# One expert at a time in the first mixture: one-hot columns as the stationary operand, and a second product that turns the rows

## The chip, the cores and the metric

The kernel runs on one core of a Trainium2 chip. The metric is the device time of one execution in microseconds (us), as the median of repeated runs. Engines are named as the profile names them: PE (TensorE), DVE (VectorE), ACT (ScalarE), POOL (GpSimd) and SP (SyncE, which here only issues DMAs).

## What is computed

Two transformer blocks on 256 tokens of 1024 features, all in float32. The change touches only the first block's mixture of experts. It has 32 experts; each token goes to two of them:

```
h = layer_norm(x) * (1 + sc2) + sh2
comb[token, expert] = group probability * softmax over the two best experts (else 0)
y[token] = sum over its experts e of
           comb[token, e] * ((silu(h[token] @ w1[e]) * (h[token] @ w3[e])) @ w2[e])
x = layer_norm(ALPHA * x + (1 + g2) * y) * ln2_g + ln2_b
```

w1[e] and w3[e] are 1024 x 512, w2[e] is 512 x 1024. Each is 2,097,152 bytes, one tile of the kernel. So the mixture reads 96 tiles, three for each expert.

## The kernel before

Every engine has one program of its own; they meet in semaphores. The order is written out by hand. After the router, a flag tells whether no expert has more than 32 tokens (CAP1). It is so for these inputs, and only that branch (`compact_experts` on PE and what belongs to it) runs. The other branch (`all_experts`) stays in the program.

**Data.** `h2` holds the normed tokens, 128 on the partitions by two halves t, before scale and shift. `onep1[:, t, 32 * e + slot]` is 1 where the token of the partition takes that slot of expert e; `gatep1` is the same times the token's weight. `XE1` holds the gathered, transposed and scaled tokens of four experts: feature 8p + k at partition p, block k, and 32 columns for each expert.

**PE, for each group of four experts** (`gather`, line 1744): 16 matmuls. The stationary operand is `h2[:, t, k::KC]` (128 x 128, every 8th feature), the moving one the one-hot columns of the four experts (128). The result fills PSUM banks 2 and 3. ACT (`gathered`, line 1053) and DVE (line 2574) each move four of the eight blocks to `XE1` with scale and shift; PE waits for both.

**PE, for each expert.** `up_compact` (line 1701): 16 matmuls, in four rounds of four column groups of 32 columns; stationary are the expert's 32 columns of `XE1`, moving are w1 and w3 with 512 columns. A semaphore `up_full` says that both tiles are read. DVE and ACT make silu(a) * b of it (`hidden1`, `silu1`). `down_compact` (line 1715): transposes of the gates (copied by POOL, `gather1`) and of the hidden rows, a wait for ACT's copy of them (`turned_out`), eight matmuls with w2 in four column groups into bank 2, `down1_full`; then a wait for DVE's multiplication by 1 + g2 (`gained`, `ye1_out`); then four matmuls that add the expert's result, weighted by the gates, to the sums in banks 4 to 7 (`down_done`).

**The order on PE**: gather of experts 0 to 3; up 0; up 1; eight products that put ALPHA * x into the sums (line 1761); down 0; up 2; down 1; up 3; down 2; then seven times a loop over four experts: gather; up(e), down(e - 1), four times; last down 31. An fp32 matmul stands as two instructions in the profile (16 matmuls are x32, with x32 weight loads); a transpose is one.

**The DMA stream.** SP issues the 96 tiles in the fixed order (expert, kind; kinds 0 and 1 are w1 and w3, kind 2 is w2): (0,0) (0,1) (1,0) (1,1) (0,2) (2,0) (2,1) (1,2) (3,0) (3,1) (2,2) ... so that, from number 3 on, number 3e is the second up tile of expert e, and (31,1) is number 93. There are six ring slots of one tile, and two other places that are used once. Ahead of each issue SP waits until the tile that held the slot has been read (`given_back`, line 601): an up tile when `up_full` of its expert has come, a down tile when `down_done` has. In the first two rounds that means:

```
tiles  8, 9     after up-projection of expert 0
tiles 10, 11    after that of expert 1
tile  12        after that of expert 2
tile  13        after down of expert 1
tiles 14, 15    after up-projection of expert 3
tile  16        after down of expert 2
tiles 17, 18    after up-projection of expert 4, and so on, two experts ahead
```

SP is in order: a tile that may not be issued yet holds back those behind it.

Another place matters for a price. In the second block, `advance` (line 2036) multiplies 64 x 64 stationary blocks with 32 columns, alternating between the upper half of the rows into the upper half of the output's partitions and the lower into the lower; its helper `product` is line 1918 and its target is given by `lane` (line 1998), which keeps both halves in one PSUM bank.

Of the kernel before, what the change touches and what calls it, by code (L numbers as in the profile page):

```python
# [23 lines left out]
P = 128  # L24
# [29 lines left out]
def constants():  # L54
    t = np.arange(P)
    same = (t[:, None] // CHUNK) == (t[None, :] // CHUNK)
    return pack({
        "ident": np.eye(P),
        "upto": same & (t[:, None] <= t[None, :]),
        "scan": np.tile((np.arange(T) % CHUNK != 0), (P, 1)),  # L60
        "seen": (t[:, None] + P * np.arange(TT)[None, :]) >= 31,
        "chunk": t[:, None] // CHUNK == np.arange(NC4)[None, :],
        "mhalf": np.full((P, 1), -0.5),
        "eps_conv": np.full((P, 1), 1e-5),
        "eps_group": np.full((P, 1), 64e-5),
        "fold": (t[:, None] % 32 == np.arange(30)[None, :]),
        "gkey": np.tile(4 - np.arange(4), (P, 1)),
        "ekey": np.tile(NE1 - np.arange(NE1), (P, 1)),
    })
# [57 lines left out]
def build(nc, A, out):  # L127
    with ExitStack() as ctx:
# [285 lines left out]
        XE1 = v3(arena(6)[:, 0:1024], KC)  # L414
        YE1, gain1 = arena(6)[:, 1024:1536], arena(6)[:, 1536:2048]
# [140 lines left out]
        def _(sp):  # L556
# [44 lines left out]
            def given_back(at, i=None):  # L601

                e, kind = order[at]
                if kind < 2:
                    sp.wait_ge(S("up_full"), 4 * (e + 1) if i is None else i * 16 + 4 * (e + 1))
                else:
                    sp.wait_ge(S("down_done"), e + 1 if i is None else i * 4 + (e + 1))
# [75 lines left out]
        def _(pool):  # L683
# [81 lines left out]
            def gather1(turn, at):  # L765
# [3 lines left out]
                if late or at > 0:  # L769
                    pool.wait_ge(S("turned1"), turn + at)  # L770
                for t in range(TT):
                    ins = nc.gpsimd.tensor_copy(gateR[:, t], mid(gatep1[:, t, cols], 4))  # L772
# [3 lines left out]
            with pool.If(fits > 0):  # L776
                pool.wait_ge(S("spread_ready"), 2)
                gather1(0, 0)
                gather1(0, 1)
                with pool.Fori(0, (NE1 - 2) // 2) as i:  # L780
                    gather1(i * 2, 2)
                    gather1(i * 2, 3)
# [79 lines left out]
        def _(act):  # L862
# [186 lines left out]
            with act.If(fits > 0):  # L1049
# [22 lines left out]
                gathered(1)  # L1072
                silu1(0, 0)
                for at in range(3):
                    turned_out(0, at)
                    silu1(0, at + 1)
# [203 lines left out]
        def _(pe):  # L1280
# [405 lines left out]
            def down(turn, at, pos):  # L1686
# [12 lines left out]
                ins.then_inc(S("down_done"), 1)  # L1699

# [14 lines left out]
            def down_compact(turn, at, pos):  # L1715
# [19 lines left out]
                ins.then_inc(S("down1_full"), 1)  # L1735
                pe.wait_ge(S("ye1_out"), turn + (at + 1))
# [7 lines left out]
            def gather(g):  # L1744

                cols = slice(0, P) if isinstance(g, int) else bass.ds(g * P, P)
                for k in range(KC):
                    for t in range(TT):
                        ins = mm(ps[:, 1024 + 128 * k:1152 + 128 * k], h2[:, t, k::KC], onep1[:, t, cols], t == 0,
                                 t == TT - 1)  # L1750
                ins.then_inc(S("comb1_full"), 1)

            def compact_experts():

                gather(0)
                pe.wait_ge(S("xe1_ready"), 2)
                up_compact(0, 0, 0)
# [6 lines left out]
                down_compact(0, 0, 4)  # L1764
                up_compact(0, 2, 5)
                down_compact(0, 1, 7)
                up_compact(0, 3, 8)
                down_compact(0, 2, 10)
# [423 lines left out]
        def _(dve):  # L2192
# [379 lines left out]
            with dve.If(fits > 0):  # L2572

                def gathered(g):

                    dve.wait_ge(S("comb1_full"), g)
                    for k in range(4, 8):
                        ins = ts(XE1[:, k, :], ps[:, 1024 + 128 * k:1152 + 128 * k], modc2[:, 8 + k:9 + k],
                                 modc2[:, k:k + 1], ALU.mult, ALU.add)
                    ins.then_inc(S("xe1_ready"), 1)  # L2580
# [16 lines left out]
                gathered(1)  # L2597
# [8 lines left out]
                for at in range(3):  # L2606
                    hidden1(0, at + 1)
                    gained(0, at)
                with dve.Fori(0, NE1 // 4 - 1) as i:
                    gathered(i + 2)  # L2610
                    for at in range(4):
                        hidden1(i * 4, 4 + at)
# [350 lines left out]
```

## Time and profile before

| | us |
|---|---|
| median of 3 runs | 1710.84 |
| lowest and highest | 1710.21, 1716.12 |
| span of the profiled execution (first to last instruction) | 1704.4 |
| median less that span | 6.4 |
| PE, DVE, ACT, POOL busy in the span | 1342.9, 406.4, 278.5, 123.3 |
| DMA traffic | 513.64 MB |
| the first mixture: first matmul to last | 520.85 to 980.2 |

The total of the profiled execution itself is not listed beside its span; the median stands for it. The page divides the span in 40 slices of 42.6 us with one digit for each engine: its busy share in tenths. The line PEclk is the granted TensorE clock in tenths of full speed; DMA and GB/s are the share and rate of the core's 16 DMA engines. The chain of work that ended last is read from step to step: each piece has its start, its length and what it was. Idle time of an engine costs nothing while another sets the pace.

### The profile page before, as it was taken

The numbers are of one execution on the slowest core, as the hardware profiler recorded it, in microseconds if no ns is written. First come the engines' busy times: TensorE is split into PE (matmuls) and PEld (weight loads), VectorE is DVE, ScalarE is ACT, GpSimd is POOL, SyncE is SP. The second block draws the span as 40 slices with busy tenths as digits, with TensorE's granted clock in tenths as the row PEclk, the third lists the DMA queues.
The fourth block names the chain that finished last, engine by engine and source line by source line (L and its number), as shares of the span: only waits on it lengthen the run. The fifth ranks groups of instructions, "written<-read, shape, count | busy, mean of one in ns | idle before, by whom it ended". The sixth has DMA issues, their size and how long they took to land.

```text
span 1704.4 us, 25705 instructions
## 1 busy us (share of the span) xinstructions
PE 1342.9 (79%) x11061; PEld 785.8 (46%) x11061; DVE 406.4 (24%) x841; ACT 278.5 (16%) x635; POOL 123.3 (7%) x234
## 2 busy tenths in 40 slices
PE   4999989899997887877787779776876666665755
PEld 1855877677763332333233268576542311311311
DVE  2012134522164222211221244554420000000001
ACT  1101213551011110110010123321120100100100
POOL 4000013000010000000000004112000000000000
PEclk8999989999999999989998989977988878887887
DMA  9775382458356999999999791300859999999997
GB/s 349 157 276 183 104 295 81 158 196 290 127 222 281 395 429 427 428 429 429 428 430 428 330 328 49 91 4 3 331 217 427 427 429 430 427 429 428 428 429 307
DMA packets 87771, 513.64 MB, mean 301 GB/s; under 512 B 9977, under 2 KB 14362, under 8 KB 63122
## 3 DMA queue, kind: packets, MB, share of 16 engines
q1 hardware_dynamic: 83874, 503.49, 72.8%
q0 software_dynamic: 3824, 9.08, 2.3%
q8 instruction: 57, 0.93, 0.2%
q14 instruction: 16, 0.13, 0.0%
HBM read 507.66 MB, written 3.15 MB: 300 GB/s over the span
## 4 chain that ended last, share of the span: by engine, by line
PE 56%; DMA 31%; DVE 4%; issue 4%; ACT 3%; POOL 1%; SPq 1%; another core or an unknown queue 0%; DVEq 0%; ACTq 0%; POOLq 0%
PE ps L1311 47%; DMA arena<-in_w_e_down 18%; DMA ring<-in_exp_w 8%; PE ps L1918 4%; DMA ring<-in_w_e_up 2%; PE ps L1740 2%; DMA ring<-in_ada_w 1%; DVE arena L2595 1%; PE ps L1724 1%; ACT arena L1070 1%; ACT arena L1057 1%; DMA arena<-in_causal 1%; PE ps L1355 0%; SPq L582 0%; PE ps L1721 0%
## 5 line engine op out<-in xcount | busy, mean ns | idle before, releaser
L1311 PE MATMUL ps<-ring,arena 128*32 128x512 f32 (+4 forms) x1876 | 263.7, 641 | 96.1 <-DMA ring<-in_exp_w 33.9
L1311 PE MATMUL ps<-hTs,ring 128*128 128x256 f32 (+2 forms) x1120 | 247.7, 383 | 2.3 <-DMA ring<-in_w_in 1.8
L1311 PE MATMUL ps<-ring,hTs 128*32 128x512 f32 (+3 forms) x1056 | 217.6, 573 | 14.5 <-ACT hTs L1263 5.7
L1311 PEld LDWEIGHTS ps<-hTs,ring 128*128 128x128 f32 (+2 forms) x1120 | 211.6, 189 | 37.4 <-DMA ring<-in_w_in 2.2
L1311 PE MATMUL ps<-arena,vv 128*32 128x512 f32 (+2 forms) x624 | 107.8, 752 | 115.5 <-DMA arena<-in_w_e_down 106.4
L1311 PEld LDWEIGHTS ps<-ring,arena 128*32 128x32 f32 (+1 forms) x1876 | 81.0, 127 | 238.7 <-issue 199.7
L1311 PE MATMUL ps<-arena 128*128 (+6 forms) x608 | 144.4, 405 | 9.7 <-issue 4.4
L1311 PEld LDWEIGHTS ps<-ring,hTs 128*32 128x32 f32 (+1 forms) x1056 | 86.5, 134 | 116.9 <-issue 97.1
L1311 PEld LDWEIGHTS ps<-arena 128*128 128x128 f32 (+2 forms) x608 | 120.8, 278 | 30.6 <-issue 22.7
L1311 PEld LDWEIGHTS ps<-arena,vv 128*32 128x32 f32 (+2 forms) x624 | 30.9, 146 | 176.9 <-issue 121.7
L2914 DVE TENSOR_TENSOR vv<-vv,ps 64x512 f32<-64x512 f32 x16 | 11.0, 690 | 329.2 <-ACT vv L1268 329.2
L1740 PE MATMUL ps<-arena 64*128 64x512 f32 x256 | 63.6, 615 | 26.0 <-DVE arena L2595 26.0
L2586 DVE COPY hTs<-ps 64x512 f32<-64x512 f32 x32 | 22.2, 693 | 223.6 <-PE ps L1311 223.6
L1311 PE MATMUL ps<-arena,ring 128*128 128x256 f32 (+2 forms) x320 | 68.7, 380 | 1.9 <-issue 1.2
L1070 ACT COPY arena<-ps 128x512 f32<-128x512 f32 x32 | 18.8, 586 | 308.3 <-PE ps L1724 308.3
L1311 PEld LDWEIGHTS ps<-arena,ring 128*128 128x128 f32 (+1 forms) x320 | 59.1, 190 | 10.9 <-issue 3.2
L1311 PE MATMUL ps<-arena,hTs 128*32 128x512 f32 x256 | 57.9, 594 | 0.0
L1740 PEld LDWEIGHTS ps<-arena 64*128 64x128 f32 x256 | 22.0, 186 | 70.2 <-DVE arena L2595 55.1
L772 POOL COPY arena<-arena 128x128 f32 (+1 forms) x64 | 17.0, 296 | 456.4 <-PE ps L1724 429.9
L2186 PE MATMUL ps<-hTs,vv 64*128 64x512 f32 x128 | 31.8, 615 | 11.3 <-ACT hTs L1273 11.3
L1273 ACT COPY hTs<-ps 128x512 f32<-128x512 f32 x16 | 9.4, 586 | 191.1 <-PE ps L1311 191.1
L901 ACT ACTIVATE arena<-ps,colv 128x256 f32<-128x256 f32 x48 | 20.2, 471 | 118.0 <-PE ps L1311 118.0
(464 smaller groups left out, 1171.9 us busy)
## 6 DMA issues: line engine op xcount, KB each, us to landing
ring<-in_exp_w SPq DMA_DIRECT2D x94, 2048.0 KB, 18.5
arena<-in_w_e_down SPq DMA_DIRECT2D x32, 2048.0 KB, 25.6
ring<-in_w_e_gate SPq DMA_DIRECT2D x24, 2048.0 KB, 29.8
ring<-in_w_e_up SPq DMA_DIRECT2D x24, 2048.0 KB, 36.0
ring<-in_w_in SPq DMA_DIRECT2D x22, 2048.0 KB, 15.0
ring<-in_ada_w SPq DMA_DIRECT2D x12, 2048.0 KB, 17.2
arena<-in_w_e_up SPq DMA_DIRECT2D x8, 2048.0 KB, 34.3
arena<-in_w_e_gate SPq DMA_DIRECT2D x8, 2048.0 KB, 33.9
```

The lines of the kernel that those rows point to most:

```text
L772: ins = nc.gpsimd.tensor_copy(gateR[:, t], mid(gatep1[:, t, cols], 4))
L901: ins = nc.scalar.activation(dst[:, 2 * j + i, :], v3(bank(job), 2)[:, i, :], func, bias=col(0, stack_col + 2 * j + i))
L1057: ins = nc.scalar.activation(XE1[:, k, :], ps[:, 1024 + 128 * k:1152 + 128 * k], ACT.Identity, bias=modc2[:, k:k + 1], scale=modc2[:, 8 + ...
L1070: nc.scalar.copy(HT1, ps[:, m * 512:m * 512 + 512]).then_inc(S("hidT1_ready"), 1)
L1311: return nc.tensor.matmul(o, lhsT, rhs, start=start, stop=stop)
L1724: ins = nc.tensor.transpose(u[:, 32 * c:32 * c + 32], hid1[:, c::4], ident[0:32, 0:32])
L1740: ins = nc.tensor.matmul(ps[:, b * 512:b * 512 + 512], HT1[r, 256 + t * P:256 + (t + 1) * P], YE1[r, :], start=False, stop=True, skip_grou ...
L1918: return nc.tensor.matmul(o, lhsT, rhs, start=start, stop=True, skip_group_check=True)
L2186: ins = nc.tensor.matmul(ps[:, b * 512:b * 512 + 512], HT2[r, 256 + t * P:256 + (t + 1) * P], YE[r, :], start=False, stop=True, skip_group ...
L2586: cp(part1, u[64:128]).then_inc(S("part_ready"), 1)
L2595: tt(YE1, ps[:, 1024:1536], gain1, ALU.mult).then_inc(S("ye1_out"), 1)
L2914: tt(hid2, hid2, ps[64:128, (j % 2) * 512:(j % 2) * 512 + 512], ALU.mult).then_inc(S("hid2_ready"), 1)
```

## The change

Instead of gathering four experts at once, each expert is gathered on its own, in two products.

`pick` takes the expert's 32 one-hot columns as the stationary operand and streams the tokens through, 512 features at a time: four matmuls, one in each column group of the array (two halves of the features by two halves of the tokens), into PSUM bank 3. ACT copies the result to SBUF (`rows1`). `place_rows` then turns it: for each of the eight k, `rows1[r, k::KC]` (64 x 64) is stationary and a stacked identity `pick` (64 x 32) is moving, for the upper and for the lower 64 partitions; the product also adds the two token halves. DVE scales and shifts the result into `XE1` in two dependent operations, for one expert (128 x 256) in place of four blocks of 128 x 128; ACT has no part in that any more.

Late one-hot columns are copied by POOL to a fixed buffer, since in a loop they would be addressed by a register. `down_compact` is split: `turn_compact` (to `down1_full`) and `combine` (from `ye1_out`). PE's order becomes, for each expert e from 2 on: pick(e), combine(e - 2), place_rows(e), wait for `xe1_ready`, up(e), turn(e - 1). The down tile is handed back at `down1_full`, not at `down_done`. In the diff, what is repeated for the static and the looped part is left out.

```diff
-                    sp.wait_ge(S("down_done"), e + 1 if i is None else i * 4 + (e + 1))
+                    sp.wait_ge(S("down1_full"), e + 1 if i is None else i * 4 + (e + 1))
...
-            def gather1(turn, at):
+            def gather1(turn, at, ahead=True):
...
+                if ahead:
+                    n = CAP1 * (at + 1)
+                    nxt = bass.ds(turn * CAP1 + n, CAP1) if late else slice(n, n + CAP1)
+                    nc.gpsimd.tensor_copy(onehot1[:, (at + 1) % 2], onep1[:, :, nxt]).then_inc(S("onehot1_ready"), 1)
...
-                def gathered(g):
-
-                    act.wait_ge(S("comb1_full"), g)
-                    for k in range(4):
-                        ins = nc.scalar.activation(XE1[:, k, :], ps[:, 1024 + 128 * k:1152 + 128 * k], ACT.Identity,
-                                                   bias=modc2[:, k:k + 1], scale=modc2[:, 8 + k:9 + k])
-                    ins.then_inc(S("xe1_ready"), 1)
+                def picked(turn, at):
+
+                    act.wait_ge(S("picked1"), turn + (at + 1))
+                    nc.scalar.copy(rows1, ps[:, 1536:2048]).then_inc(S("rows1_out"), 1)
...
                 with act.Fori(0, NE1 // 4 - 1) as i:
-                    gathered(i + 2)
                     for at in range(4):
+                        picked(i * 4, 4 + at)
                         turned_out(i * 4, 3 + at)
                         silu1(i * 4, 4 + at)
...
-            def gather(g):
-
-                cols = slice(0, P) if isinstance(g, int) else bass.ds(g * P, P)
+            def pick(turn, at):
+
+                late = not isinstance(turn, int)
+                if late:
+                    pe.wait_ge(S("onehot1_ready"), turn + (at - 3))
+                for half in range(2):
+                    for t in range(TT):
+                        q = 2 * half + t
+                        one = onehot1[:, at % 2, t, :] if late else onep1[:, t, CAP1 * at:CAP1 * at + CAP1]
+                        ins = mm(ps[32 * q:32 * q + 32, 1536:2048], one,
+                                 h2[:, t, 512 * half:512 * half + 512])
+                ins.then_inc(S("picked1"), 1)
+
+            def place_rows(turn, at):
+
+                pe.wait_ge(S("rows1_out"), turn + (at + 1))
+                pe.sem_inc(S("level_begun"), 1)
                 for k in range(KC):
-                    for t in range(TT):
-                        ins = mm(ps[:, 1024 + 128 * k:1152 + 128 * k], h2[:, t, k::KC], onep1[:, t, cols], t == 0,
-                                 t == TT - 1)
+                    for half in range(2):
+                        r = slice(64 * half, 64 * half + 64)
+                        ins = mm(ps[r, 1536 + CAP1 * k:1536 + CAP1 * k + CAP1], rows1[r, k::KC], C("pick")[r])
                 ins.then_inc(S("comb1_full"), 1)
...
-                gather(0)
+                pick(0, 0)
+                place_rows(0, 0)
+                pe.wait_ge(S("xe1_ready"), 1)
+                up_compact(0, 0, 0)
+                pick(0, 1)
+                place_rows(0, 1)
                 pe.wait_ge(S("xe1_ready"), 2)
-                up_compact(0, 0, 0)
                 up_compact(0, 1, 2)
...
                 with pe.Fori(0, NE1 // 4 - 1) as i:
-                    gather(i + 1)
-                    pe.wait_ge(S("xe1_ready"), i * 2 + 4)
                     for m in range(4):
+                        pick(i * 4, 4 + m)
+                        combine(i * 4, 2 + m)
+                        place_rows(i * 4, 4 + m)
+                        pe.wait_ge(S("xe1_ready"), i * 4 + (5 + m))
                         up_compact(i * 4, 4 + m, 11 + 3 * m)
-                        down_compact(i * 4, 3 + m, 13 + 3 * m)
-                down_compact(0, NE1 - 1, 3 * NE1 - 1)
+                        turn_compact(i * 4, 3 + m, 13 + 3 * m)
+                combine(0, NE1 - 2)
+                turn_compact(0, NE1 - 1, 3 * NE1 - 1)
+                combine(0, NE1 - 1)
...
-                def gathered(g):
-
-                    dve.wait_ge(S("comb1_full"), g)
-                    for k in range(4, 8):
-                        ins = ts(XE1[:, k, :], ps[:, 1024 + 128 * k:1152 + 128 * k], modc2[:, 8 + k:9 + k],
-                                 modc2[:, k:k + 1], ALU.mult, ALU.add)
-                    ins.then_inc(S("xe1_ready"), 1)
+                def picked(turn, at):
+
+                    xe = XE1[:, :, CAP1 * (at % 4):CAP1 * (at % 4) + CAP1]
+                    dve.wait_ge(S("comb1_full"), turn + (at + 1))
+                    tt(xe, v3(ps[:, 1536:1792], KC), last(modc2[:, 8:16], CAP1), ALU.mult).then_inc(S("scaled1"), 1)
+                    dve.wait_ge(S("scaled1"), turn + (at + 1))
+                    tt(xe, xe, last(modc2[:, 0:8], CAP1), ALU.add).then_inc(S("xe1_ready"), 1)
```

## Rows read from the trace of the kernel before

**Rows 1.** The page: span, then PE clock and DMA share in 40 slices.
```profile
span 1704.4 us, 25705 instructions
PEclk8999989999999999989998989977988878887887
DMA  9775382458356999999999791300859999999997
```

**Rows 2.** By stretches: length, busy PE, PEld, DVE, ACT, POOL, then clock, DMA share, GB/s.
```profile
580.00:590.00 10.00, 8.51 (x66) 2.80 (x62) 2.75 (x4) 1.14 (x2) 0.53 (x2) 1.00 0.75 292
592.00:650.00 58.00, 47.25 (x300) 20.79 (x300) 14.25 (x24) 7.20 (x14) 2.66 (x10) 0.94 1.01 429
890.00:962.00 72.00, 53.90 (x338) 22.51 (x330) 15.09 (x24) 7.19 (x14) 2.67 (x10) 0.93 1.01 428
```

**Rows 3.** Waits in 600 to 962 us: total, times, longest.
```profile
PE ps L1311 <- DMA ring<-in_exp_w: 29.2, 10, 4.7
```

**Rows 4.** The chain that ended last, the stage's end: start us, us, what.
```profile
942.16 20.22 DMA ring<-in_exp_w
962.51 4.91 PE ps L1311 x32
```

**Rows 5.** SP in order of time: start us, us; tiles 8 and 9, 14 and 15, 17 and 18.
```profile
534.06 0.81 SPq L598 DMA_DIRECT2D ring<-in_exp_w  x2
560.84 0.81 SPq L598 DMA_DIRECT2D ring<-in_exp_w  x2
581.75 0.80 SPq L598 DMA_DIRECT2D ring<-in_exp_w  x2
```

**Rows 6.** The same chain, the stage's start: gather, up 0 and 1, products on x.
```profile
520.85 7.93 PE ps L1311 x32
...
530.36 7.07 PE ps L1311 x64
537.43 3.63 PE ps L1761 x8
```

**Rows 7.** The same chain, one expert without a gather, up to the next up-projection.
```profile
547.28 3.57 PE ps L1311 x32
551.85 0.59 ACT arena L1070
552.48 1.97 PE ps L1311 x16
554.48 0.70 DVE arena L2595
555.22 1.99 PE ps L1740 x8
557.21 3.57 PE ps L1311 x32
```

**Rows 8.** The same chain: the second gather, and the up-projection behind it.
```profile
567.14 7.83 PE ps L1311 x32
576.76 4.93 PE ps L1311 x32
```

**Rows 9.** Weight loads of one gather; PE in order of time in the second block.
```profile
L1311 PEld LDWEIGHTS ps<-arena 128*128 128x128 f32 x32 | 7.7, 334 | 0.8 <-issue 0.8
...
1149.65 0.54 PE L1918 MATMUL ps<-vv,ring 64*64 64x64 f32 x12
1150.02 0.49 PE L1918 MATMUL ps<-ring,vv 64*64 64x32 f32 x12
1150.35 0.54 PE L1918 MATMUL ps<-vv,ring 64*64 64x64 f32 x12
```

**Rows 10.** Groups by line: count, busy us, mean ns, idle time before them.
```profile
L2311 DVE TENSOR_TENSOR vv<-ps,brow 128x256 f32<-128x256 f32 x4 | 1.7, 424 | 14.2 <-PE ps L1311 14.2
...
L772 POOL COPY arena<-arena 128x128 f32 (+1 forms) x64 | 17.0, 296 | 456.4 <-PE ps L1724 429.9
```

**Rows 11.** A stretch at the stage's start, as rows 2.
```profile
521.00:524.00 3.00, 3.00 (x13) 3.00 (x14) 1.04 (x1) 0.00 (x0) 0.52 (x2) 0.50 0.99 423
```

More of the change, by code:

```diff
@@ L68, in constants @@
         "ekey": np.tile(NE1 - np.arange(NE1), (P, 1)),
+        "pick": (t[:, None] % CHUNK == np.arange(CHUNK)[None, :]),
     })
@@ L414, in build @@
         XE1 = v3(arena(6)[:, 0:1024], KC)
+        rows1 = brow[:, 1024:1536]
+        onehot1 = v4(hTs[:, 128:256], 2, TT)
         YE1, gain1 = arena(6)[:, 1024:1536], arena(6)[:, 1536:2048]
@@ L777, in _ @@
                 pool.wait_ge(S("spread_ready"), 2)
[L778 to L782, printed above, removed]
+                for at in range(3):
+                    gather1(0, at, False)
+                gather1(0, 3)
+                with pool.Fori(0, (NE1 - 6) // 2) as i:
+                    gather1(i * 2, 4)
+                    gather1(i * 2, 5)
+                gather1(0, NE1 - 2)
+                gather1(0, NE1 - 1, False)
             pool.wait_ge(S("down_done"), NE1)
@@ L1070, in turned_out @@
                     nc.scalar.copy(HT1, ps[:, m * 512:m * 512 + 512]).then_inc(S("hidT1_ready"), 1)
-                gathered(1)
+                picked(0, 0)
+                picked(0, 1)
                 silu1(0, 0)
-                for at in range(3):
-                    turned_out(0, at)
-                    silu1(0, at + 1)
+                turned_out(0, 0)
+                silu1(0, 1)
+                for at in range(2, 4):
+                    picked(0, at)
+                    turned_out(0, at - 1)
+                    silu1(0, at)
                 with act.Fori(0, NE1 // 4 - 1) as i:
-                    gathered(i + 2)
                     for at in range(4):
+                        picked(i * 4, 4 + at)
                         turned_out(i * 4, 3 + at)
@@ L1699, in down @@
                 ins.then_inc(S("down_done"), 1)
+                pe.wait_ge(S("down_done"), turn + (at + 1))
+                pe.sem_inc(S("down1_full"), 1)
             def up_compact(turn, at, pos):
@@ L1713, in up_compact, with turn_compact @@
                 ins.then_inc(S("up_full"), 4)
-            def down_compact(turn, at, pos):
+            def turn_compact(turn, at, pos):
                 u = ps[:, (at % 2) * 512:(at % 2) * 512 + 512]
@@ L1735, in down_compact, with combine @@
                 ins.then_inc(S("down1_full"), 1)
+            def combine(turn, at):
                 pe.wait_ge(S("ye1_out"), turn + (at + 1))
@@ L1763, in compact_experts @@
                                      stop=True, skip_group_check=True)
[L1764 to L1768, printed above, removed]
+                turn_compact(0, 0, 4)
+                for at, pos in ((2, 5), (3, 8)):
+                    pick(0, at)
+                    combine(0, at - 2)
+                    place_rows(0, at)
+                    pe.wait_ge(S("xe1_ready"), at + 1)
+                    up_compact(0, at, pos)
+                    turn_compact(0, at - 1, pos + 2)
                 with pe.Fori(0, NE1 // 4 - 1) as i:
-                    gather(i + 1)
-                    pe.wait_ge(S("xe1_ready"), i * 2 + 4)
                     for m in range(4):
+                        pick(i * 4, 4 + m)
+                        combine(i * 4, 2 + m)
+                        place_rows(i * 4, 4 + m)
+                        pe.wait_ge(S("xe1_ready"), i * 4 + (5 + m))
                         up_compact(i * 4, 4 + m, 11 + 3 * m)
-                        down_compact(i * 4, 3 + m, 13 + 3 * m)
-                down_compact(0, NE1 - 1, 3 * NE1 - 1)
+                        turn_compact(i * 4, 3 + m, 13 + 3 * m)
+                combine(0, NE1 - 2)
+                turn_compact(0, NE1 - 1, 3 * NE1 - 1)
+                combine(0, NE1 - 1)
             def all_experts():
@@ L2595, in gained @@
                     tt(YE1, ps[:, 1024:1536], gain1, ALU.mult).then_inc(S("ye1_out"), 1)
-                gathered(1)
+                picked(0, 0)
+                picked(0, 1)
                 all_out(dve, "g2b", 2)
@@ L2605, in _ @@
                 hidden1(0, 0)
-                for at in range(3):
-                    hidden1(0, at + 1)
-                    gained(0, at)
+                hidden1(0, 1)
+                gained(0, 0)
+                for at in range(2, 4):
+                    picked(0, at)
+                    hidden1(0, at)
+                    gained(0, at - 1)
                 with dve.Fori(0, NE1 // 4 - 1) as i:
-                    gathered(i + 2)
                     for at in range(4):
+                        picked(i * 4, 4 + at)
                         hidden1(i * 4, 4 + at)
```

## The prediction

> **What bounds the kernel now.** I began with the page [rows 1]: DMA stands at 9 tenths in slices 15 to 22, and the table by stretches [rows 2] puts the first mixture there: from 592 to 962 us its 16 DMA engines are fully busy at 428 to 429 GB/s while PE works 47 us of 58 and 54 of 72. A tile of 2.097 MB at 428.5 GB/s is 4.89 us, an expert (three tiles) 14.68 us. The waits [rows 3] show the same from PE's side: in 600 to 962 us it waits 29.2 us for expert tiles. The chain [rows 4] ends the stage with a DMA: the last up-projection begins at 962.51, when its tile lands, and the mixture is over 17.7 us later. So inside the stage nothing that PE does counts, as long as it keeps up. What counts is when the DMA stream becomes unbroken. That is set in the ramp: SP hands out a slot only when PE has read it [rows 5]. Tiles 8 and 9 go out at 534.06, tiles 14 and 15 at 560.84, tiles 17 and 18 at 581.75, each pair right after an up-projection (U0, U3, U4; Un is the end of expert n's). The last gap lies ahead of 17: 292 GB/s in 580 to 590 [rows 2]. From 581.75 to 962.5 the stream carries 77 tiles (17 to 93) in 380.75 us without a gap. The last gap alone decides: of all issues in the ramp, the latest "issue plus the tiles still to come" wins.
>
> **The change, part by part.**
>
> *Gather out.* Before, four experts are gathered at once: 7.9 us of matmuls, and the next matmul at 530.36 [rows 6, 8], so 9.5 us ahead of expert 0 and 9.5/4 = 2.4 us per expert after it. One expert without it takes 557.21 - 547.28 = 9.93 us [rows 7]: up 3.57, transposes 0.98, ACT's copy with its way 0.65, down 1.97, DVE's gain with its way 0.75, combine 1.99. Together 12.3 us.
>
> *Pick in.* Four matmuls with 512 columns in four column groups are one of the four rounds of an up-projection (3.57/4 = 0.9 us) [rows 7]. They go where PE sat idle for the gain (0.75), so the combine starts about 0.2 us later. For experts 0 and 1 nothing hides them: 1.05 each, and 2.0 for the first at the clock of 0.50 that PE has there [rows 11].
>
> *ACT's copy of the rows* is the size of its other copy, 0.59 us, 0.66 with its way [rows 7]. In the loop it runs under the 1.99 us combine: nothing; without that cover it is 0.66.
>
> *Place in*: 16 matmuls, 32 weight loads, 64 columns with a stride of 8. Two rows bound it. Contiguous 64x64 loads in the two diagonal quarters run 24 in 0.70 us (1149.65 to 1150.35) [rows 9], 29 ns each: 32 are 0.93, about 1.1 us with the drain. The gather's loads, 128 columns at that stride, come every 238 ns (32 in 7.7 us) [rows 9]; half as many columns, 119 ns. If the quarters load side by side, 16 pairs are 1.9, 2.1 us with the drain; one after the other, 3.8, 4.0 us. I take 2.1: stride from the gather, pairing from the contiguous row.
>
> The Trainium skill, TensorE: Matmul & The Clock Gate, section LDWEIGHTS, prices a load by its columns alone, 107 ns for 128. The gather's 238 ns do not agree; by the page's rule place would be about 1.1 us.
>
> *DVE's scale and shift*: two dependent operations of 128x256. A tensor-tensor of that size out of PSUM takes 0.424 [rows 10]; two, with hand-overs of about 0.07 each, are 1.05 us, wholly exposed, since PE waits for xe1_ready ahead of the up-projection. Its floor is 0.85. Queued behind that wait are the up-projection and then the transposes.
>
> *GpSimd's one-hot copy* follows the wait it already had, and is of the size of its gate copies, 0.3 us; its idle time ahead of 64 such copies is 456 us [rows 10], so nothing. *SP's wait* on down1_full instead of down_done hands back a down slot some 2.7 us (0.75 + 1.99) earlier; before, these came behind other queued tiles, so nothing.
>
> *Per expert*, at full clock: 9.93 + 0.2 + 2.1 + 1.05 = 13.3 us against 12.3, so PE loses 1.0 per expert, still under 14.68.
>
> *The ramp.* PE starts at 520.85 at half clock. Pick 2.0, copy 0.66, place 2.1, DVE 1.05: 526.7. The up-projection at 4.9, as one after an idle time [rows 4] (3.57 at the full clock, 7.1 at the half): U0 = 531.6, 2.5 earlier than now. Expert 1: 1.05 + 0.66 + 2.1 + 1.05 + 3.57 = 8.4: U1 = 540.0 (now 537.4). The eight products on x, 3.63 [rows 6], turn and down 3.6, pick 0.95, combine 1.99, place 2.1, DVE 1.05, up 3.57: U2 = 556.9 (now 550.9). One cycle on: U3 = 570.2 (now 560.8), U4 = 583.5 (now 581.7).
>
> *The stream.* From 17 on 380.75 us are needed, 4.89 more for each earlier tile. Tile 8: 531.6 + 424.8 = 956.4. Tile 12: 556.9 + 405.2 = 962.1. Tile 14: 570.2 + 395.4 = 965.6. Tile 17: 583.5 + 380.75 = 964.2. The latest wins: 965.6 against 962.5 now, **3.1 us later**. The 17.7 us after it hold the same work in the same order. What follows starts from the end of the mixture and moves with it. The span becomes 1704.4 + 3.1 = 1707.5; the median of the runs, 1710.84, lies 6.4 above that span, so 1714.
>
> So the early start is real but is not kept: it fills the gap ahead of tile 8 and opens ones ahead of tiles 12 and 14, since each of experts 1 to 3 pays its own place and DVE step where one gather had paid for all four.
>
> **The rivals.**
>
> *PE becomes the bound* (slower). The up-projection of 31 can start at U3 + 28 cycles - 3.57. That passes 965.6 from a cycle of 14.25 us on. The 13.3 hold at full clock, but the granted clock in this stage is 0.93 to 0.94 [rows 2]. What PE really used before was 14.68 less its waits, 29.2/25 = 1.17: 13.5, so 1.2 above the 12.3 of the rows. If the lost clock stays as it is, the cycle is 14.5: 0.2 x 28 = 5 to 7 us more, 1719 to 1721; five more up-projections as slow as 4.93, at 1.4 us each, make 1728. For it: the clock fell to 0.5 after the gather with its idle time (the up-projection at 576.76 took 4.93) [rows 8], and now a place and an idle microsecond stand ahead of every up-projection. Against: gaps of 0.65 and 0.75 left the clock full [rows 7], and one half of the old losses followed DMA waits, which shrink as PE falls behind.
>
> *Place runs one quarter after the other* (slower by much). 4.0 us instead of 2.1: cycle 15.2, U3 = 570.2 + 4 x 1.9 = 577.8, the last up-projection at 577.8 + 28 x 15.2 - 3.57 = 999.8: 37 us later, 1748. Against: the 29 ns rows are of `advance`, whose `lane` (line 1998) puts both halves into one bank too.
> The Trainium skill, TensorEngine Tiling (Array Packing), Gotcha 1: PSUM Pressure, says that different row tiles can't access one PSUM bank at the same time, which is just this case. By it the time would be 1748; the 29 ns do not agree.
>
> *Place is cheap.* At 1.1 us the cycle is 12.3 and U3 = 566.2; tile 14 ends at 961.6, tile 17 (578.5) at 959.3: 0.9 us earlier, 1710.
>
> *The early start is kept in full* (faster by more than 0.5%). This needs every issue after tile 8 to keep pace with U0: tile 14 would have to go out before 558.5, 2.3 us ahead of now, with two more cycles of at least 12.3 behind U1. I see no room for it.
>
> *It does nothing*: the gaps that it fills and those that it opens are equal, 1711. The numbers of tiles 12 to 17 lie within 4 us of each other, so this merges with the forecast.
>
> **How the numbers follow.** Forecast (the ramp decides, 1709 to 1718 with the uncertain clock of the first experts) 0.52; PE bound 0.31 (1717 to 1728); serial place 0.09; cheap place 0.05; early start kept 0.03. Half a per cent, 8.6 us, is about what a measurement here can tell from no change. Within it: the forecast, cheap place and 0.05 of PE bound, 0.62; slower: the other 0.26 of PE bound and serial place, 0.35; faster 0.03. The likeliest is 1714. The range goes from 1707 (cheap place, U0 at full clock, and the runs' own spread) to 1734, between PE bound and serial place.
>
> **What would show it.** Tiles 8 and 9 issued at 530 to 533, 14 and 15 at 568 to 573; gaps in the DMA rows near 552 and 567, none after 595. The 64x64 products: a burst of 2.1 us per expert (1.1 and 4.0 are the rivals). The two DVE steps 0.42 each. PE's waits for tiles: many of about 1 us in place of ten of up to 4.7; none at all, and DMA under 428 GB/s, would be PE bound. The up-projections' lengths (3.6 or 5 to 7) tell the clock. I am wrong if the stage is bound by something other than slots and bytes, or if the clock falls ahead of every up-projection.

## The result

| | before | after |
|---|---|---|
| median of 16 runs, us | 1714.38 | 1718.88 |
| lowest to highest | 1709.5 to 1720.9 | 1714.2 to 1727.4 |
| span of the profiled execution | 1704.4 | 1719.7 |
| ratio after / before, 95% interval | | 1.0040, 1.0026 to 1.0054 |

The change costs 0.4%, about 7 us (4.5 to 9.3), and that is clear of noise; the two medians stand 4.5 us apart, the lower end of that interval. The forecast was 3 us slower, 1714 where before stood at 1710.84; the later runs of before moved its median to 1714.38, so in the ratio the forecast was 1.0018. Two profiled executions of before differ by 4.3 us in their spans (1704.4 and 1708.7), so single spans can't carry a difference of this size. The length of the mixture can: from its first matmul to the end of the last combine it is 459.3 and 459.4 us in the two profiles of before, and 467.1 and 468.9 in two of after. All times "in" below count from that first matmul (520.85 before, 524.37 after). a_again and b_again are after and before, each profiled once more; they, and the kernels whose names begin with e, are described under the experiments.

The page of after: the mixture's slices 15 to 22 stand at 427 to 429 GB/s, the rate of before [rows 2], and slice 14 at 8 tenths and 339 GB/s where it was at 9 tenths [rows 1]. The loss is ahead of the unbroken stretch.

```profile
span 1719.7 us, 27848 instructions
PEclk9999989999998999989999889967989797888878
DMA  9684472457357899999999781300759999999997
GB/s 350 148 284 175 114 281 83 161 198 276 126 220 294 339 428 429 428 427 429 428 428 428 335 322 51 91 4 3 304 199 428 427 429 429 428 428 429 428 428 309
```

The same table of stretches as rows 2, for the ramp of after (columns as there). The stream breaks twice, in 556 to 563 us (105 GB/s) and in 573 to 577 us (33 GB/s), and not after 582; from 700 to 962 PE is busy 219 us of 262 and the rate is full. PE waited 17.0 us for tiles in 600 to 955 us, in seven waits (last row, from the waits: total, times, longest).

```profile
550.00:556.00 6.00, 5.68 (x50) 2.39 (x50) 1.37 (x2) 1.38 (x3) 0.24 (x2) 1.00 1.00 421
556.00:563.00 7.00, 5.68 (x57) 2.66 (x56) 2.04 (x4) 0.29 (x1) 0.26 (x2) 1.00 0.33 105
563.00:568.00 5.00, 4.65 (x32) 1.37 (x33) 1.56 (x3) 1.44 (x3) 0.27 (x2) 1.00 0.84 347
568.00:573.00 5.00, 4.01 (x46) 2.59 (x48) 0.85 (x2) 0.00 (x0) 0.00 (x0) 0.76 1.01 423
573.00:577.00 4.00, 4.00 (x34) 1.31 (x23) 0.75 (x2) 0.00 (x0) 0.00 (x0) 0.88 0.08 33
...
582.00:592.00 10.00, 8.15 (x86) 4.29 (x86) 2.71 (x5) 1.13 (x2) 0.71 (x3) 1.00 1.02 434
...
700.00:962.00 262.00, 219.35 (x1818) 96.13 (x1822) 63.77 (x107) 30.94 (x54) 12.71 (x54) 0.92 1.01 428
```
```profile
PE ps L1322 <- DMA ring<-in_exp_w: 17.0, 7, 2.7
```

SP's issues of after, which answer to rows 5: tiles 8 and 9, 10 and 11, then 12, then 14 and 15, then 17 and 18.

```profile
535.28 0.80 SPq L601 DMA_DIRECT2D ring<-in_exp_w  x2
545.28 0.80 SPq L601 DMA_DIRECT2D ring<-in_exp_w  x2
561.77 0.33 SPq L601 DMA_DIRECT2D ring<-in_exp_w  x1
576.20 0.80 SPq L601 DMA_DIRECT2D ring<-in_exp_w  x2
589.40 0.80 SPq L601 DMA_DIRECT2D ring<-in_exp_w  x2
```

In us after the first matmul of the mixture, the pair 8, 9 goes out at 10.9 (before 13.2), the pair 14, 15 at 51.8 (before 40.0). The first is the head start, the second its loss.

Expert 3 in the chain of after, against rows 7. The 2.78 us piece is the down product (1.97) and the pick (0.81) that follows it at once. Then come combine, place, the two steps of DVE, and an up-projection that takes 5.04 where 3.64 is the fast value.

```profile
563.35 2.78 PE ps L1322 x24
566.13 1.94 PE ps L1756 x8
568.07 2.06 PE ps L1322 x32
570.16 0.44 DVE arena L2619
570.62 0.44 DVE arena L2621
571.10 5.04 PE ps L1322 x32
```

### The profile page after: what moved, and what is told of

Same layout as the page of the kernel before. It is cut to its first block, busy times and chain, and to the rows that moved or that the text cites. A ratio compares the mean times of both kernels' runs of the same rounds, so it can differ in the third digit from the quotient of the medians.

```text
span 1719.7 us, 27848 instructions
## 1 busy us (share of the span) xinstructions
PE 1377.9 (80%) x12085; PEld 800.2 (47%) x12085; DVE 422.3 (25%) x873; ACT 285.3 (17%) x635; POOL 127.9 (7%) x262
## 4 chain that ended last, share of the span: by engine, by line
PE 56%; DMA 31%; DVE 4%; issue 4%; ACT 3%; POOL 1%; SPq 1%; another core or an unknown queue 0%; DVEq 0%; ACTq 0%; POOLq 0%
PE ps L1322 46%; DMA arena<-in_w_e_down 21%; DMA ring<-in_exp_w 8%; PE ps L1959 4%; PE ps L1756 2%; DMA ring<-in_ada_w 1%; PE ps L1737 1%; ACT arena L1077 1%; DMA arena<-in_causal 1%; PE ps L1366 1%; DVE arena L2619 1%; DVE arena L2621 1%; SPq L585 0%; PE ps L1734 0%; PE ps L1504 0%
## 5 line engine op out<-in xcount | busy, mean ns | idle before, releaser
L1322 PE MATMUL ps<-arena 128*128 (+6 forms) x384 | 85.5, 428 | 10.7 <-issue 4.5
L1322 PE MATMUL ps<-arena,hTs 128*32 128x512 f32 x480 | 87.1, 593 | 0.0
L1322 PEld LDWEIGHTS ps<-cst,brow 64*64 64x64 f32 (+1 forms) x1056 | 66.0, 212 | 27.2 <-issue 27.2
L1322 PEld LDWEIGHTS ps<-arena 128*128 128x128 f32 (+2 forms) x384 | 60.4, 228 | 26.8 <-issue 17.6
L1077 ACT COPY arena<-ps 128x512 f32<-128x512 f32 x32 | 18.7, 585 | 319.8 <-PE ps L1737 319.8
L1322 PE MATMUL ps<-cst,brow 64*64 64x32 f32 (+1 forms) x1056 | 69.6, 282 | 1.6 <-ACT brow L1066 1.6
L2619 DVE TENSOR_TENSOR arena<-ps,stats 128x256 f32<-128x256 f32 x32 | 13.6, 425 | 136.4 <-PE ps L1322 136.4
## 6 DMA issues: line engine op xcount, KB each, us to landing
ring<-in_ada_w SPq DMA_DIRECT2D x12, 2048.0 KB, 16.4
```

Source lines behind the costliest of these rows:

```text
L1077: nc.scalar.copy(HT1, ps[:, m * 512:m * 512 + 512]).then_inc(S("hidT1_ready"), 1)
L1322: return nc.tensor.matmul(o, lhsT, rhs, start=start, stop=stop)
L2619: tt(xe, v3(ps[:, 1536:1792], KC), last(modc2[:, 8:16], CAP1), ALU.mult).then_inc(S("scaled1"), 1)
```

## The experiments

The theory (the ramp theory below) is the prediction's: PE keeps up in the loop, and the last up-projection starts when the slot handed back latest, plus the tiles still to come, allows it. Its rival (PE-bound) is that PE's cycle in the loop sets the end. The table has what all the profiles but that of e6_double show. "Latest issue" is the tile whose issue gives the latest end, with its time in; "by the stream" adds what before needs from that tile on: 380.75 us from tile 17, and 4.89 for each earlier one. Ratios are to before, with 95% intervals; where there is none, there is one execution. The experiments' diffs show only the part on PE where other engines' programs had to follow.

The last start, "measured", is the better yardstick, since the mixture's length also holds the last up-projection itself. Where that one took 3.64 us (e1_again, e7_fill, e8_gaps, e9_gaps) the mixture ended 16.4 us after the last start, elsewhere, where it took 4.9 to 6.0, 17.7 to 18.7 us after it.

| kernel | mixture, us | latest issue | last up-projection, by the stream | measured | ratio |
|---|---|---|---|---|---|
| before, twice | 459.3, 459.4 | 17 at 60.9 | (its own) | 441.7, 441.6 | 1 |
| after | 467.1 | 14 at 51.8 | 447.2 | 449.1 | 1.0040 (1.0026 to 1.0054) |
| a_again | 468.9 | 14 at 53.3 | 448.8 | 450.8 | |
| e1_hybrid | 458.7 | 8 at 14.9 | 439.7 | 440.7 | 0.9954 (0.9935 to 0.9974) |
| e1_again | 455.0 | 8 at 13.2 | 438.0 | 438.6 | |
| e2_reverse | 474.1 | 17 at 74.8 | 455.6 | 455.6 | 1.0065 (1.0040 to 1.0090) |
| e3_hold | 466.0 | 14 at 50.2 | 445.6 | 447.9 | 1.0024 (1.0009 to 1.0040) |
| e4_contig | 461.2 | 14 at 46.7 | 442.1 | 443.1 | 0.9991 (0.9972 to 1.0010) |
| e7_fill | 463.3 | 14 at 50.6 | 446.0 | 446.9 | 0.9999 (0.9988 to 1.0010) |
| e8_gaps | 458.2 | 14 at 45.3 | 440.8 | 441.8 | 0.9984 (0.9966 to 1.0002) |
| e9_gaps | 455.6 | 14 at 42.8 | 438.2 | 439.2 | 0.9967 (0.9950 to 0.9984) |
| e10_split | 457.9 | 14 at 42.5 | 437.9 | 439.1 | 0.9972 (0.9956 to 0.9987) |

### The two halves of the change, apart

**e1_hybrid** keeps the old gather for experts 0 to 3 and the new way in the loop.

```diff
-                pick(0, 0)
-                place_rows(0, 0)
-                pe.wait_ge(S("xe1_ready"), 1)
+                for k in range(KC):
+                    for t in range(TT):
+                        ins = mm(ps[:, 1024 + 128 * k:1152 + 128 * k], h2[:, t, k::KC], onep1[:, t, 0:P], t == 0,
+                                 t == TT - 1)
+                ins.then_inc(S("comb1_full"), 4)
+                pe.wait_ge(S("rows1_out"), 1)
+                pe.wait_ge(S("xe1_ready"), 4)
                 up_compact(0, 0, 0)
-                pick(0, 1)
-                place_rows(0, 1)
-                pe.wait_ge(S("xe1_ready"), 2)
                 up_compact(0, 1, 2)
```

> Experts 0 to 3 gathered at once as before the change, experts 4 to 31 one by one as after it. Ramp theory (the latest slot handed back in the ramp sets the end): the up-projection of 0 ends 13.2 us after the stage's first matmul and tile 8 is the latest issue, so the last up-projection starts 438 us after that matmul and the mixture takes 455.7 us, 3.6 less than before and 11 less than after. PE-bound theory (the cycle in the loop, 13.2 us and more, sets the end): the loop is that of after, so the mixture takes 465 to 467 us as after.

Measured: 458.7 us, 3 more than the 455.7 expected, and a time 0.46% under before. Of after's 8 us nothing is left, though the loop is that of after. The tile that counts is number 8, as expected, but it went out at 14.9 in and not at 13.2: the first two up-projections took 8.77 us together, where before took 7.07 [rows 6] for the same instructions.

```profile
533.16 8.77 PE ps L1324 x64
```

The same kernel was profiled again for this:

> e1_hybrid profiled once more. Its first two up-projections took 8.8 us where those of before took 7.1, at the same instructions; if that was the clock's chance, they take 7.1 here, the mixture takes 456 to 457 us instead of 458.7, and its landing again follows tile 8 by 424.8 us.

There tile 8 went out at 13.2 in (534.52 less 521.32), and the mixture took 455.0 us, 1 under the 456 to 457 expected. So two executions of one kernel differ by 3.7 us: 1.7 in U0 and 1.6 in the last up-projection (5.25 us, then 3.64), which is what slow and fast up-projections make. Tile 8 in the second execution:

```profile
534.52 0.80 SPq L601 DMA_DIRECT2D ring<-in_exp_w  x2
```

**e2_reverse** has the new way for experts 0 to 3 and the old gather in the loop.

```diff
+                combine(0, 2)
                 with pe.Fori(0, NE1 // 4 - 1) as i:
+                    cols = bass.ds((i + 1) * P, P)
+                    for k in range(KC):
+                        for t in range(TT):
+                            ins = mm(ps[:, 1024 + 128 * k:1152 + 128 * k], h2[:, t, k::KC], onep1[:, t, cols], t == 0,
+                                     t == TT - 1)
+                    ins.then_inc(S("comb1_full"), 1)
+                    pe.wait_ge(S("xe1_ready"), i * 2 + 6)
                     for m in range(4):
-                        pick(i * 4, 4 + m)
-                        combine(i * 4, 2 + m)
-                        place_rows(i * 4, 4 + m)
-                        pe.wait_ge(S("xe1_ready"), i * 4 + (5 + m))
                         up_compact(i * 4, 4 + m, 11 + 3 * m)
                         turn_compact(i * 4, 3 + m, 13 + 3 * m)
+                        combine(i * 4, 3 + m)
```

> The opposite mix: experts 0 to 3 one by one, experts 4 to 31 by the gather of four. Ramp theory: the up-projection of 3 ends late as in after (51.8 us in), that of 4 comes 20.9 us later behind the gather, so tiles 17 and 18 are the latest and the mixture takes 471 us, 4 longer than after and 12 longer than before, although its loop is that of before. PE-bound theory: the loop's cycle is again 12.3 us, so the mixture takes 459 to 460 us as before.

Measured: 474.1 us, 3 more than the 471 expected, and 0.65% over before, the slowest of the set but one, with the loop of before. Tiles 17 and 18 go out at 600.01, 74.8 in, and the last up-projection follows exactly as the stream says, at 980.77 (first row SP in order of time, the others the chain).

```profile
600.01 0.80 SPq L601 DMA_DIRECT2D ring<-in_exp_w  x2
```
```profile
959.91 20.72 DMA ring<-in_exp_w
...
980.77 5.71 PE ps L1323 x32
```

These two decide between the theories: the end follows the ramp, with either loop.

### Prices

**e4_contig** lets ACT write the rows sorted by k, so that place loads adjacent columns.

```diff
-                    nc.scalar.copy(rows1, ps[:, 1536:2048]).then_inc(S("rows1_out"), 1)
+                    nc.scalar.copy(rows1.rearrange("q (k p) -> q k p", k=KC),
+                                   ps[:, 1536:2048].rearrange("q (p k) -> q k p", k=KC)).then_inc(S("rows1_out"), 1)
...
-                        ins = mm(ps[r, 1536 + CAP1 * k:1536 + CAP1 * k + CAP1], rows1[r, k::KC], C("pick")[r])
+                        ins = mm(ps[r, 1536 + CAP1 * k:1536 + CAP1 * k + CAP1], rows1[r, 64 * k:64 * k + 64], C("pick")[r])
```

> As after, but ACT writes the rows in the order of k, so that the second product loads 64 adjacent columns. My price for the stride: the second product falls from 2.06 to about 1.1 us, the cycle from 13.2 to 12.2, the up-projection of 3 ends 4 us sooner, the mixture takes 461 to 462 us, 5 less than after. Rival (a load is priced by its columns alone, stride or not): the product stays at 2.06 us and the mixture at 467.

Place falls to 1.08 us, as the contiguous row of rows 9 had said, and the mixture to 461.2; ACT's copy stays at 0.59. The cycle is 565.05 less 553.01, 12.04 us. The up-projection of 3 ended 5.1 us sooner than in after (46.7 in), not 4: the four places give 3.1 of it (0.2, 1.0, 1.0 and 1.0), and the rest is clock, since the up-projections of 1 and 3 took 3.64 here and that of 0 1.1 longer. So the price of the stride is shown by the product itself, and only in part by the mixture's length. The chain of e4_contig:

```profile
553.01 3.64 PE ps L1323 x32
556.65 0.37 PE ps L1735 x2
557.02 0.60 PE ps L1738 x4
557.65 0.59 ACT arena L1078
558.28 2.78 PE ps L1323 x24
561.07 1.94 PE ps L1757 x8
563.01 1.08 PE ps L1323 x32
564.11 0.44 DVE arena L2620
564.57 0.44 DVE arena L2622
565.05 3.64 PE ps L1323 x32
```

**e6_double** issues the 16 products of place twice.

```diff
-                for k in range(KC):
+                for k in [*range(KC), *range(KC)]:
```

> As after, with the 16 products of place issued twice, so 2.06 us more per expert on PE. My model has two limits. PE's own pace: cycle 15.3, the up-projection of 3 ends 60 us in, the last one starts 60 + 28 x 15.3 - 3.6 = 485 us in, the mixture takes 502 us, 35 more than after, and DMA is no longer at 428 GB/s. If only the ramp counted: tile 14 goes out 8.2 us later and the mixture takes 475 us.

Measured: one run of 1804.4 us, a mixture of 553.4 us. So there is a pace from which PE is the bound, and the direction is right, but my size is far off: 86 us over after, not 35. The cycle is 17.1 us (615.20 to 632.05 to 649.20 to 666.06), not 15.3. The chain and the stretch show why: no up-projection is fast any more (5.3 to 5.9 us instead of 3.6), at a granted clock of 0.87 in 600 to 650 us and 0.83 in 650 to 700, and DMA is down to 363 and 367 GB/s there. With 17.1 in the formula, 62.8 + 28 x 17.06 - 5.6 = 534.9 for the last start and 18 after it, 553, is what was measured.

```profile
695.57 3.98 PE ps L1322 x64
...
699.58 0.43 DVE arena L2619
...
700.03 0.44 DVE arena L2621
...
700.70 5.34 PE ps L1322 x32
```
```profile
600.00:650.00 50.00, 44.63 (x402) 22.30 (x398) 10.79 (x18) 5.17 (x9) 2.13 (x9) 0.87 0.89 363
```

**e7_fill** puts unused work into the gap in which PE waits for DVE.

```diff
                 ins.then_inc(S("comb1_full"), 1)
+                for n in range(2):
+                    mm(ps[:, at % 2 * 512:at % 2 * 512 + 256], ident, h2[:, 0, 0:256])
```

> As after, with two unused products of 256 columns (0.86 us) in the gap in which PE waits for DVE's scale and shift, into a bank that is about to be overwritten. Clock theory (the gap and the sparse product ahead of it let the clock fall, and the up-projection behind pays 1.4 us): the up-projections of the ramp take 3.6 us, that of 3 ends 49 to 50 us in instead of 51.8, the mixture takes 464 to 465 us instead of 467. Rival (the clock falls for other reasons): up-projections of 5 us stay, and the mixture takes 467 us or 1 to 3 more, for the fillers' own time.

Measured: 463.3 us, ratio 0.9999, where after has 1.0040; the intervals don't touch. Unused work alone takes some 4 us off the mixture. In 600 to 650 us the clock is 1.00 (after 0.97), from 700 to 962 0.97 (after 0.92). Place, the filler and the up-projection of 3 stand merged as 6.67 us, which is 2.06 + 1.0 + 3.6. For expert 1 nothing was gained (from U0 to U1 it is again 10.0 us): the filler took 2.05 us there and the up-projection 4.35. So U3 came at 50.6 and not at 49.5. Most of the gain therefore lies not in the ramp but at the end. Against after's 467.1, 1.2 us are in U3 (51.8 to 50.6), 1.0 in what the last start is late by the stream (1.9 to 0.9), and 1.6 in the last up-projection itself (5.22 to 3.64, last row below).

```profile
566.19 6.67 PE ps L1322 x68
...
969.26 3.64 PE ps L1322 x32
```
```profile
600.00:650.00 50.00, 46.95 (x405) 22.41 (x408) 13.74 (x24) 6.89 (x12) 2.85 (x12) 1.00 1.01 429
...
700.00:962.00 262.00, 230.70 (x1905) 107.50 (x1908) 64.03 (x107) 30.98 (x54) 12.80 (x54) 0.97 1.01 428
```

**e3_hold** hands the down slot back at `down_done`, as before the change.

```diff
-                    sp.wait_ge(S("down1_full"), e + 1 if i is None else i * 4 + (e + 1))
+                    sp.wait_ge(S("down_done"), e + 1 if i is None else i * 4 + (e + 1))
```

> As after, but SP again waits for down_done before it hands back a down slot. My step (the earlier hand-back is worth nothing, since other tiles stand in the queue ahead of it): the mixture takes 467 us as in after, within 1 us. Rival (it is worth its 2.7 us somewhere in the ramp, where tile 13 or 16 starts a gap): 469 to 470 us.

Measured: 466.0 us. It is 1 to 3 us shorter than after's two, since its up-projections of 1, 2 and 3 all took 3.6 us in this execution and U3 came at 50.2. That alone could hide a cost, so the rival is judged from tile 14 on: its issue is followed by the last start after 397.7 us here, after 397.3 and 397.4 in after and a_again. The 2.7 us of the rival are not there.

### Both kernels once more

> The kernel before, profiled once more, to see how much of a difference between two profiled executions is chance. Both theories: the mixture again takes 459 us if its clock falls at the same places; each up-projection of the ramp that falls into a half-clock stretch adds 1.4 to 3.5 us, so 459 to 463; the work ahead of it and behind it differs by up to 4 us on each side.

> The kernel after, profiled once more: the mixture takes 467 us, or 464 to 466 if one up-projection fewer of the ramp falls into a half-clock stretch; the latest issue is again that of tile 14, and the last up-projection starts 395 to 397 us after it.

Before repeats to 0.1 us in this stage. After does not, and 468.9 lies outside both values that were expected: in a_again the up-projections of 0, 1 and 2 were slow and that of 3 fast, in after those of 0, 1 and 3. The last start follows tile 14 by 397.4 us, 2.0 more than the stream. The trace shows where most of these 2.0 went. The up-projection of 4 was slow too (4.99 us), so tile 17 went out at 67.9 in, and by the rule it ends at 448.7, level with tile 14. Behind its issue the stream opens a third time, to 339 GB/s over 7 us, which is 1.5 us of it (estimated from that rate against 428.5). e3_hold shows the same: tile 17 ends within 0.1 us of tile 14, 342 GB/s in 589 to 596 us, and a last start 2.3 us late. So "the latest issue wins" holds to 1 us or so where it stands alone; where two are level, the second gap costs time as well. In a_again:

```profile
589.00:596.00 7.00, 6.33 (x50) 2.37 (x44) 2.75 (x4) 1.73 (x3) 0.71 (x3) 1.00 0.90 339
```

### Versions that keep the head start

**e8_gaps** is e4_contig with the four products on x moved into the gaps of experts 0 and 1.

```diff
                 pick(0, 0)
+                pe.wait_ge(S("spread_ready"), 3)
+                on_x(4)
                 place_rows(0, 0)
+                on_x(5)
                 pe.wait_ge(S("xe1_ready"), 1)
                 up_compact(0, 0, 0)
                 pick(0, 1)
+                on_x(6)
                 place_rows(0, 1)
+                on_x(7)
                 pe.wait_ge(S("xe1_ready"), 2)
                 up_compact(0, 1, 2)
```

> As e4_contig, and the four products on x, 3.63 us on PE's path between the up-projection of 1 and the turn of 0, go into the gaps in which PE waits for ACT and DVE for experts 0 and 1. Only the ramp changes against e4_contig. Ramp theory: the up-projection of 3 ends 3 us sooner, and the mixture takes 457 to 458 us, 2 less than before and 9 to 10 less than after. PE-bound theory: no change against e4_contig beyond 0.5 us.

458.2 us, 3.0 less than e4_contig. Only 1.4 of this is the ramp's (U3 and the last start came 1.4 sooner, where 3 were expected); the other 1.7 is the last up-projection, 3.64 us here and 5.34 there. The first product on x had to wait until 524.99 for DVE, so the up-projection of 0 ended 13.6 in and gave the head start away.

**e9_gaps** places them later: after expert 0's second product, in the two gaps of expert 1, and in the turn of 0. The diff is against e8_gaps.

```diff
+                place_rows(0, 0)
                 pe.wait_ge(S("spread_ready"), 3)
                 on_x(4)
-                place_rows(0, 0)
-                on_x(5)
...
                 pick(0, 1)
-                on_x(6)
+                on_x(5)
                 place_rows(0, 1)
-                on_x(7)
+                on_x(6)
...
-                turn_compact(0, 0, 4)
+                turn_compact(0, 0, 4, lambda: on_x(7))
```

> As e8_gaps, but no product on x stands ahead of expert 0's second product, where it waited for DVE; they stand in four gaps later on. Ramp theory: the up-projection of 0 ends 10 to 11 us in, that of 3 at 42.5, tile 14 is the latest, and the mixture takes 455 to 456 us, 3 to 4 less than before and 2 less than e8_gaps; time 0.995 to 0.997 of before. PE-bound theory: as e8_gaps and e4_contig, since the loop is the same.

455.6 us and 0.9967, as expected on both counts. The last start is 2.5 us sooner than that of before and 3.9 sooner than that of e4_contig, with the same loop. Tiles 14 and 15 go out at 564.21, 42.8 in (SP in order of time):

```profile
564.21 0.81 SPq L601 DMA_DIRECT2D ring<-in_exp_w  x2
```

**e10_split** is e9_gaps with the combine halved around place.

```diff
-                        combine(i * 4, 2 + m)
+                        combine(i * 4, 2 + m, [0])
                         place_rows(i * 4, 4 + m)
+                        combine(i * 4, 2 + m, [1])
```

> As e9_gaps, with the combine split: its first half under ACT's copy of the rows, its second under DVE's scale and shift, in the ramp and in the loop. Ramp theory: the cycle falls from 12.0 to 11.2 us, the up-projection of 3 ends 41 us in instead of 42.8, the mixture takes 453 to 454 us, 5 to 6 less than before; time 0.995 to 0.997 of before. If the early tiles had stopped counting (the stream bound by bytes alone from the start), it would stay at e9_gaps' 455.6.

The mixture took 457.9 us and missed its 453 to 454. The cycle fell to 11.2 us (549.39 to 560.58 in the chain), but U0 came at 12.2 instead of 10.8, so U3 moved only from 42.8 to 42.5, and the last up-projection took 5.96 us. The time, 0.9972, can't be told from that of e9_gaps. The best ratio is that of e1_hybrid, 0.9954; its interval overlaps those of both.

## Why the prediction was right, and where it was off

The bound and the mechanism were right. The latest issue is that of tile 14, the head start at tile 8 is real (2.3 us in after and 1.1 in a_again; 2.5 forecast) and is not kept, gaps open ahead of tiles 12 and 14, in after none after 595, and the loop did not count but for 0.9 us at its end. PE's waits were not the many of about 1 us that were forecast, but seven, of up to 2.7.

The time by itself would not have shown this. 1718.9, with before's median 3.5 us higher than when the forecast was made, lies outside the forecast's own 1709 to 1718 and inside the 1717 to 1728 of PE bound. What decides for the ramp are e1_hybrid, e2_reverse and the traces. The 6.4 us between span and median are no fixed cost either: in every profiled run whose time is listed only 1.6 to 1.7 us lie between an execution's time and its span. The forecast took no harm, since it comes to the median plus 3.1 in either case.

The prices of the new steps held: pick 0.81 (0.9), place 2.06 (2.1), DVE 0.44 and 0.44 (0.42 each), combine 1.94 (1.99), the cycle at full clock 13.2 (13.3). The choice for place, stride from the gather and pairing from the contiguous row, was shown by e4_contig. Of the two rules of the Trainium skill weighed there, a load priced by its columns alone (TensorE: Matmul & The Clock Gate, LDWEIGHTS) fits the contiguous form (1.08 us, 1.1 by the prediction's estimate), but not the fall from 2.06 to 1.08 us when only the stride goes. By the other, row tiles can't share a PSUM bank (the Trainium skill, TensorEngine Tiling, Gotcha 1: PSUM Pressure), which would have made it 4.0; here both halves write into one bank, and place took 2.06.

The term that was too small is the up-projection in the ramp. The sum took 4.9 us for that of 0 and 3.57 for 1, 2 and 3; in after those of 1 and 3 took 5.25 and 5.04, 3.2 us more, against 0.7 us that the other steps came in under. So U3 was 51.8 in and not 49.4 (570.2 less 520.85), and 53.3 in a_again. The rest of the difference, 1.9 and 2.0 us, stands at the end: the last up-projection starts that much later than the stream alone says. In after 0.9 of it is that PE reached it behind the tile (957.94 + 14.68 = 972.6, start 973.50), for the up-projection before it took 6.17; the other 1.0 is open. In a_again some 1.5 is the gap behind tile 17, told above. The chain of after:

```profile
957.94 6.17 PE ps L1322 x32
...
973.50 5.22 PE ps L1322 x32
```

Together this is 7.8 to 9.5 us for the mixture, against 3.1 forecast and 6.9 measured in the runs (4.5 by the medians).

I had put the falling clock into the rival "PE becomes the bound", as a matter of the loop. It did not become the bound, but came near it: PE still waits 17.0 us for tiles in 600 to 955, 0.7 for each expert, so its own cycle was about 14.0 us, where the forecast put the edge at 14.25 (an estimate from those rows). The fall acts where no slack absorbs it, in the ramp and in the last experts; e7_fill shows that this clock, and not the instructions, is worth some 4 us, 1.2 of it in the ramp. And where PE does become the bound, e6_double, I had the price too low by 50 us, since the full-clock rows stop holding exactly there. The 1748 that I gave for serial place (cycle 15.2, as against 15.3 forecast for e6_double, which took 1804.4) would by this have been about 1800, an estimate.

The cheap place, 1710 forecast, was tried as e4_contig: 0.9991 of before, interval 0.9972 to 1.0010.

Open: what exactly makes the clock fall ahead of an up-projection. e7_fill puts work into the idle gap and raises the clock, which names the gap as one cause. Place, the sparse product ahead of the gap, has a part too: with the gap left as it was (about 1 us), place twice as long left no up-projection of the loop fast of those that the trace shows whole (e6_double). At half the length those of 2 and 3 were fast in all three kernels with this gap (e4, e8, e9), where three of eight were slow with place as in after (after, a_again, e2, e3). The second comparison is small and may be chance. And e4, e8, e9 and e10 are by their times 1.5 to 3.5 us better than by the length of the mixture. The two profiled executions of before may be a reason: one took 1710.4 us, and the span of the other, with 1.6 added, gives 1706.0, both under its median of 1714.4. With spreads of 7 to 14 us between runs that is not settled.

## What to carry to other kernels

Where a stage is bound by a prefetched stream, list when each slot is handed back and add the stream that is still to come; the largest sum is the end, and only work ahead of that one issue is worth anything, as long as the engine keeps up and no second issue comes within some tenths of a us of it. A batched step that is split into one per item may start sooner and still lose, if items 1 to 3 now pay what item 0 paid for all: keep the batch for the ramp (e1_hybrid), or take other work off the ramp's path (e9_gaps). Allow for the slow clock in dense products behind a gap (here 5.0 to 5.3 us for 3.6 in two of experts 1 to 3), above all in a variant that leaves the engine no slack.

## What the hardware showed that I had not expected

Place with its strided weight loads hardly feels the clock: it took 2.15 us for expert 0, at a granted clock of 0.50, and 2.06 at the full one. The contiguous form took 1.94 at 0.50 and 1.08 at the full one. Both kernels' chains, after first, then e4_contig:

```profile
527.10 2.15 PE ps L1322 x32
...
568.07 2.06 PE ps L1322 x32
```
```profile
524.74 1.94 PE ps L1323 x32
...
550.97 1.08 PE ps L1323 x32
```

An idle gap of 0.97 us stood ahead of up-projections that took 5.0 to 5.3 us in place of 3.64. Filling it with about 1 us of unused products brought the ratio to before from 1.0040 to 0.9999 (e7_fill).
